# The tail of an encoder layer with experts: last turning moved ahead, pair sums on TensorE, stores by tile and by half

### What does this kernel compute?

```python
def encoder_layer(x, c, ...):
    ...
    h2 = rms_norm(x, norm2_g) * (1 + sc2) + sh2
    x = x + g2 * hier_moe(h2, rg_w, rg_b, re_w, re_b, w_gate, w_up, w_down)
    return x

def hier_moe(h, ...):
    ...
    for e in range(N_EXPERTS):
        he = jax.nn.silu(t @ w_gate[e]) * (t @ w_up[e])
        out = out + dense_w[:, e:e + 1] * (he @ w_down[e])
    ...

def trunk(x, c):
    for l in range(DEPTH):
        x = encoder_layer(x, c, *[p[l] for p in layer_params])
    return rms_norm(x, final_norm_g)
```

### Which lines change?

The last tile's `he` is turned between the two halves of the contraction ahead, into a place of its own (`heT_last`), and ScalarE and VectorE split it ahead of emptying the previous row. The last contraction goes by column halves, into banks 7 and 4; each half of the row is emptied and stored as it is done, the first by SyncE's queue. TensorE then does nine filling matmuls (`keep_clock(FILLING, ...)`, fp32, 128x512, result unused). ScalarE writes eight 128x128 diagonal matrices of the weights over constants no longer needed, and TensorE adds each pair by fp32 products with the diagonals into PSUM; VectorE multiplies the sum from PSUM by the gate. SyncE stores each tile of the result when it is normalised; the last tile is normalised and stored in two column halves. The square root's table is loaded by a small activation ahead of the last splits.

```diff
...
 SPLIT_SLOTS = 2
 PIECE = 1024
 GAINS = 48
+FILLING = 9
 QUAD = 32
 SCRATCH = 4096
...
                      placed_over("half_high1", "mqk", 2048, [P, 4, COLS])[:, :, :],
                      placed_over("half_high2", "rot_pT", 3072, [P, 4, COLS])[:, :, :],
                      placed_over("half_high3", "hm", 0, [P, 4, COLS])[:, :, :]]
+        heT_last = [placed_over("heT_last_high", "rot_pT", 0, [P, KF, P])[:, :, :],
+                    placed_over("heT_last_low", "rot_pT", KF * P, [P, KF, P])[:, :, :]]
+        diagonals = early[:, P:P + 2 * TT * P].rearrange("p (n t) -> p n t", t=P)
         router_w = oTf[:, 1536:1696].rearrange("p (k n) -> p k n", k=KD)
         fgain = g1b[:, 0, :]
         junk = g1b[:, 1, :]
...
+        LAST_BANKS = ((0, 1), (2, 3), (5, 6), (4, 7))
...
             e = expert(last_pair * 2 + 1)
             sp.wait_ge(half_used, half_count(last_pair * 2, DOWN, 1) + 1)
             load_down(e, 1)
+            sp.wait_ge(y_act, last_pair * 2 + 2)
+            sp.dma_start(y_rows[bass.ds((last_pair * 2 + 1) * P, P), 0:COLS], ybuf[:, 1, 0:COLS]
+                         ).then_inc(last_stored, 16)
+            for t in range(TT):
+                r, tt = t // TPR, t % TPR
+                sp.wait_ge(y_ready, t + 1)
+                cols = slice(0, D if t < TT - 1 else COLS)
+                sp.dma_start(y_out[r][0, tt * P:(tt + 1) * P, cols], xbuf[:, t, cols]).then_inc(out_stored, 16)
+            sp.wait_ge(out_stored, 16 * (TT + 1))
         @block.tensor
...
                     mm = pe.transpose(bank_heT[:, k * P:(k + 1) * P], v[:, k, :], ident)
                 mm.then_inc(heT_full, 1)
-            def contract(s, q):
-
-
-                for h in range(2):
+            def contract(s, q, halves=range(2)):
+
+
+                for h in halves:
                     wait_low(s, DOWN, h)
                     n = half_place(q == 0, DOWN, h)
                     w = [half_high[n][:, :, :].rearrange("p a b -> p (a b)").rearrange("p (k n) -> p k n", k=2),
...
             with pe.Fori(2, last_pair + 1) as i:
                 tile_step(i * 2 + -1, 1, i + 1, True)
                 tile_step(i * 2, 0, i + 1, True)
-            tile_step(last_pair * 2 + 1, 1, None, True)
+            pe.wait_ge(silu_done, last_pair * 2 + 1)
+            expand(last_pair * 2 + 1, 1, GATE, True)
+            pe.wait_ge(he_ready, last_pair * 2 + 1)
+            expand(last_pair * 2 + 1, 1, UP)
+            pe.wait_ge(heT_ready, last_pair * 2 + 1)
+            pe.wait_ge(y_act, last_pair * 2)
+            pe.wait_ge(y_dve, last_pair * 2)
+            contract(last_pair * 2 + 1, 0, range(1))
+            pe.wait_ge(he_ready, last_pair * 2 + 2)
+            turn_he(1)
+            contract(last_pair * 2 + 1, 0, range(1, 2))
+
+
             pe.wait_ge(heT_ready, last_pair * 2 + 2)
-            pe.wait_ge(y_act, last_pair * 2 + 1)
-            pe.wait_ge(y_dve, last_pair * 2 + 1)
             for h in range(2):
                 pe.wait_ge(low_dve, last_pair * 12 + (11 + h))
-                n = (2 + h) % 4
-                w = [half_high[n][:, :, :].rearrange("p a b -> p (a b)").rearrange("p (k n) -> p k n", k=2),
-                     low_of(5, h).rearrange("p a b -> p (a b)").rearrange("p (k n) -> p k n", k=2)]
-                for c in range(2):
-                    mm = split_product(psum[:, 5 + c, :], lambda a, k: heT[a][:, 2 * h + k, :],
+            for c in range(2):
+                for h in range(2):
+                    n = (2 + h) % 4
+                    w = [half_high[n][:, :, :].rearrange("p a b -> p (a b)").rearrange("p (k n) -> p k n", k=2),
+                         low_of(5, h).rearrange("p a b -> p (a b)").rearrange("p (k n) -> p k n", k=2)]
+                    mm = split_product(psum[:, (7, 4)[c], :], lambda a, k: heT_last[a][:, 2 * h + k, :],
                                        lambda b, k: w[b][:, k, c * COLS:(c + 1) * COLS], 2,
                                        start=(h == 0), stop=(h == 1))
-                mm.then_inc(half_used, 1)
+                mm.then_inc(y_full, 1)
+
+
+            keep_clock(FILLING, psum[:, 0, :], xbuf[:, 0, 0:COLS])
+            pe.wait_ge(diagonals_ready, 2 * TT)
+            for t in range(TT):
+                if t >= 2:
+                    pe.wait_ge(y_act, last_pair * 2 + (t - 1))
+                    pe.wait_ge(y_dve, last_pair * 2 + (t - 1))
+                for n in range(2):
+                    pe.wait_ge(pair_landed[2 * t + n], 16)
+                    for c in range(2):
+                        mm = pe.matmul(psum[:, LAST_BANKS[t][c], :], diagonals[:, 2 * t + n, :],
+                                       pair[2 * t + n][:, c * COLS:(c + 1) * COLS], start=(n == 0), stop=(n == 1))
+                mm.then_inc(sum_full, 1)
         @block.scalar
...
             def silu(q):
                 act.activation(sg[:, q, :], psum[:, 0, :], ACT.Silu).then_inc(silu_done, 1)
-            def empty_he():
-                act.activation(heT[0], psum[:, 2, :].rearrange("p (k t) -> p k t", k=KF), ACT.Copy
+            def empty_he(out=heT[0]):
+                act.activation(out, psum[:, 2, :].rearrange("p (k t) -> p k t", k=KF), ACT.Copy
                                ).then_inc(heT_high, 1)
             def last_row(s, q, stored):
...
                     act.wait_ge(half_used, half_count(s, UP, 1) + 1)
                     empty_x()
                     high_of(s + 1, 1 - q, UP, 0, fills_next)
+                    last_row(s, 1 - q, stored)
+                    act.wait_ge(heT_full, s + 1)
+                    empty_he()
                 else:
                     last_high(last_pair)
-                last_row(s, 1 - q, stored)
-                if last:
+                    act.activation(small[:, 57:58], eps[:, :], ACT.Sqrt)
+                    act.wait_ge(heT_full, s + 1)
+                    empty_he(heT_last[0])
+                    last_row(s, 1 - q, stored)
                     store_row(s + -1, 1 - q)
-                act.wait_ge(heT_full, s + 1)
-                empty_he()
             def last_high(pairs):
...
                 tile_step(i * 2 + -1, 1, i, i + 1, i + -1)
                 tile_step(i * 2, 0, i, i + 1, i + -1)
             tile_step(last_pair * 2 + 1, 1, last_pair + 1, None, last_pair, last=True)
-            act.wait_ge(half_used, last_pair * 12 + 12)
+            act.wait_ge(top_ready, 1)
+            for t in range(TT):
+                for n in range(2):
+                    act.activation(diagonals[:, 2 * t + n, :], ident, ACT.Copy, scale=topw[:, t, n:n + 1]
+                                   ).then_inc(diagonals_ready, 1)
             act.wait_ge(y_stored[1], last_pair * 16)
-            act.activation(ybuf[:, 1, 0:COLS], psum[:, 5, :], ACT.Copy).then_inc(y_act, 1)
-            act.wait_ge(y_act, last_pair * 2 + 2)
+            act.wait_ge(y_full, 1)
+            act.activation(ybuf[:, 1, 0:COLS], psum[:, 7, :], ACT.Copy).then_inc(y_act, 1)
+            act.wait_ge(y_stored[0], last_pair * 16 + 16)
+            act.activation(small[:, 56:57], eps[:, :], ACT.Copy).then_inc(rows_stored, 1)
             act.wait_ge(y_dve, last_pair * 2 + 2)
-            act.dma_start(y_rows[bass.ds((last_pair * 2 + 1) * P, P), :], ybuf[:, 1, :]).then_inc(y_stored[1], 16)
-            act.wait_ge(y_stored[0], last_pair * 16 + 16)
-            act.wait_ge(y_stored[1], last_pair * 16 + 16)
-            act.activation(small[:, 56:57], eps[:, :], ACT.Copy).then_inc(rows_stored, 1)
-
-
-            def weight_first(t):
-                act.wait_ge(pair_landed[2 * t], 16)
-                act.activation(pair[2 * t], pair[2 * t], ACT.Copy, scale=topw[:, t, 0:1]).then_inc(first_ready, 1)
-
-            weight_first(0)
-            weight_first(1)
+            act.dma_start(y_rows[bass.ds((last_pair * 2 + 1) * P, P), COLS:D], ybuf[:, 1, COLS:D]
+                          ).then_inc(last_stored, 16)
+
             for t in range(TT):
                 act.wait_ge(x2_ready, t + 1)
                 link(act.activation(junk, xbuf[:, t, :], ACT.Square, accum_out=small[:, 48 + t:49 + t]))
                 act.activation(small[:, 52 + t:53 + t], small[:, 48 + t:49 + t], ACT.Sqrt, scale=1.0 / D,
                                bias=eps[:, 0:1]).then_inc(x2_root, 1)
-                if t + 2 < TT:
-                    weight_first(t + 2)
-            for t in range(TT):
-                act.wait_ge(y_ready, t + 1)
-                r, tt = t // TPR, t % TPR
-                act.dma_start(y_out[r][0, tt * P:(tt + 1) * P, :], xbuf[:, t, :]).then_inc(out_stored, 16)
-            act.wait_ge(out_stored, 16 * TT)
+            act.wait_ge(y_ready, TT + 1)
+            act.dma_start(y_out[REQS - 1][0, (TPR - 1) * P:TPR * P, COLS:D], xbuf[:, TT - 1, COLS:D]
+                          ).then_inc(out_stored, 16)
+            act.wait_ge(out_stored, 16 * (TT + 1))
         @block.vector
...
                 link(dve.tensor_scalar(t4, gate_exps[:, 16:20], 1.0, None, ALU.add))
```

(38 more changed lines are left out.)

### Where does the old version spend its time?

The page is one execution under the profiler, slowest core; times in us unless marked ns, Lnnn a source line. Parts: engine busy times, 40 slices in busy tenths (PEclk is TensorE's granted clock), DMA queues, the critical chain, the costliest instruction groups (busy, mean ns, idle before and its releaser), DMA issues.

```text
span 775.8 us, 9948 instructions
## 1 busy us (share of the span) xinstructions
PE 709.9 (92%) x3694; PEld 564.7 (73%) x3694; DVE 518.1 (67%) x655; ACT 401.4 (52%) x488; POOL 172.3 (22%) x107
## 2 busy tenths in 40 slices
PE   3889999999999999999999899999999999999800
PEld 3567677777888788888888577888888888888600
DVE  2635653802545445887128799999999999999537
ACT  4432225223645636323225278777777777777323
POOL 0003233333223132359640100000011000000040
PEclk9999999999999999999998799999999999999965
DMA  9992677758415522575803599999999999994163
GB/s 314 298 284 75 183 235 241 244 161 233 123 28 207 146 82 70 202 221 201 325 0 123 187 419 378 374 405 389 393 410 393 395 405 388 388 392 168 74 230 122
DMA packets 79615, 192.22 MB, mean 248 GB/s; under 512 B 14350, under 2 KB 55574, under 8 KB 73436
## 3 DMA queue, kind: packets, MB, share of 16 engines
q1 hardware_dynamic: 72196, 169.86, 62.1%
q0 software_dynamic: 4272, 11.31, 4.0%
q10 hardware_dynamic: 3112, 10.59, 3.4%
HBM read 179.10 MB, written 16.83 MB: 253 GB/s over the span
## 4 chain that ended last, share of the span: by engine, by line
PE 67%; DVE 11%; issue 10%; ACT 5%; SPq 4%; DMA 2%; POOLq 0%; POOL 0%; DVEq 0%; ACTq 0%
PE psum L819 53%; PE psum L903 2%; ACT xbuf L1443 2%; SPq L671 2%; ACT xbuf L1451 2%; PE psum L1224 2%; PE psum L936 2%; SPq L638 2%; PE psum L1077 1%; DVE moe_low L2241 1%; PE psum L889 1%; DVE xbuf L1874 1%; DVE stat L1879 1%; DMA slot<-ada_w 1%; PE psum L1100 1%
## 5 line engine op out<-in xcount | busy, mean ns | idle before, releaser
L2354 POOL TENSOR_TENSOR low_ring<-front_ring,high_ring 128x1024 fp32r<-128x1024 f32 x49 | 119.4, 2440 | 262.1 <-ACT high_ring L1348 262.1
L1348 ACT ACTIVATE high_ring<-front_ring 128x1024 fp32r<-128x1024 f32 x51 | 53.9, 1056 | 172.7 <-PE psum L819 121.0
L2241 DVE TENSOR_TENSOR moe_low<-front_ring,half_high 128x2048 fp32r<-128x2048 f32 x48 | 109.3, 2290 | 12.5 <-ACT half_high L1532 12.2
L819 PE MATMUL psum<-h_low,high_ring 128*128 128x512 f32 x288 | 107.2, 390 | 0.0
L819 PE MATMUL psum<-half_high,xsT_low 128*128 128x512 f32 x256 | 102.1, 399 | 2.7 <-DVE moe_low L2241 1.4
L819 PE MATMUL psum<-half_high,xsT_high 128*128 128x512 f32 x256 | 100.3, 392 | 0.0
L819 PE MATMUL psum<-moe_low,xsT_high 128*128 128x512 f32 x256 | 100.2, 391 | 0.0
L1532 ACT ACTIVATE half_high<-front_ring 128x2048 fp32r<-128x2048 f32 x48 | 91.7, 1916 | 12.0 <-PE psum L819 9.8
L819 PE MATMUL psum<-h_high,low_ring 128*128 128x512 f32 x224 | 91.2, 407 | 1.2 <-DVE low_ring L1742 1.2
L819 PE MATMUL psum<-h_high,high_ring 128*128 128x512 f32 x224 | 87.4, 390 | 0.0
L2241 DVE TENSOR_TENSOR moe_low<-slots,half_high 128x2048 fp32r<-128x2048 f32 x32 | 73.1, 2287 | 1.0 <-ACT half_high L1532 0.9
(11 more groups left out here) (314 smaller groups left out, 1277.4 us busy)
## 6 DMA issues: line engine op xcount, KB each, us to landing
front_ring<-w_down SPq DMA_DIRECT2D x16, 2048.0 KB, 10.6
front_ring<-w_in SPq DMA_DIRECT2D x34, 512.0 KB, 6.1
xbuf<-ada_w SPq DMA_DIRECT2D x32, 512.0 KB, 4.4
slot<-w_gate SPq DMA_DIRECT2D x8, 2048.0 KB, 10.4
front_ring<-w_up SPq DMA_DIRECT2D x8, 2048.0 KB, 10.4
slots<-w_up SPq DMA_DIRECT2D x8, 2048.0 KB, 10.8
slots<-w_gate SPq DMA_DIRECT2D x8, 2048.0 KB, 10.2
y_rows<-inout ACTq DMA_DIRECT2D x16, 512.0 KB, 10.6
```

Of the source, the lines that this page charges most:

```text
L819: mm = pe.matmul(out, lhs(a, k), rhs(b, k), start=(start and k == 0 and a == 1), stop=(stop and k == count - 1 and (a, b) == (0, 0)))
L1348: act.activation(dst, src.rearrange("p (k n) -> p k n", k=KD), ACT.Copy).then_inc(high_ready, 1)
L2241: dve.tensor_tensor(low_of(slot, h), half_of(slot, h), half_high[place].bitcast(F32), ALU.subtract).then_inc(low_dve, 1)
L2354: pool.tensor_tensor(low, src, high.bitcast(F32), ALU.subtract).then_inc(low_ready, 1)
```

### How long did it take before?

| what | us |
| --- | --- |
| measured, median of 3 (lowest to highest) | 775.78 (775.69 to 776.03) |
| span of the profiled execution | 775.8 |
| contraction ahead of the last: its last matmul starts | 728.30 |
| last turning starts | 728.53 |
| store of the last row issued | 739.71 |
| first of eight gathers issued; the last one | 742.89; 752.23 |
| ScalarE weights the first row of the first pair | 747.23 |
| VectorE: one normalisation (reciprocal, then product) | 0.157, then 1.285 |
| VectorE: last normalisation starts, lasting 1.28 | 769.32 |
| y_rows store of 512 KB, issue to landing | 2.6 |
| result stores of 512 KB, issue to landing (first two; last two) | 3.1; 4.6 |

### Did it help?

The edit saved 0.87% of the run time.

The kernel after takes 768.11 us (median of four runs, 766.61 to 769.60) against 775.90 us before (775.69 to 776.47): a ratio of 0.9913 (95% interval 0.9894 to 0.9931, as with every ratio below), a gain of 7.8 us. The forecast was 768.5 us, with a range from 766 to 773.

A forecast was written before the change was run, and what follows sets the result against it. One thing at a time bounds the tail: last contraction, row store, gather, VectorE's sums. Pairs at 745.4 us, plus 1.7, four times 2.5, three at 1.45 and 3.1, gave 764.7; stores about 3, end near 768. Predicted 768.5 us, range 766 to 773.

The forecast's parts named there:

- The turning ahead: Last contraction in the tail: input ready when the contraction before ends, so 24 matmuls end near 734.7 us, 4.1 us earlier.
- The gathers: Gathers of the pairs after the second half-row's store: one hop less, 4.4 us earlier in all, first pairs at about 745.4.
- An fp32 product of 128x512: TensorE's matmuls for the pair sums: estimated 0.87 us each at full clock, from five that took 7.36 us near 0.59.
- The clock was held likely to stay up: TensorE's clock during the pair sums: continuous work got it back in both earlier stretches, so half clock throughout was held unlikely.
- a gap that costs a few us at half clock: TensorE between fill and pairs: a gap could cost a few us at half clock, with the end near 771 us.
- its slowest case: Half clock through the sums: 16 products at 1.7 us run from 743 to 770, end near 779; slower given 0.05.
- The sum from the first pair to the last product: Tail from pairs at 745.4 us through products, sums, normalisations, last square, root and halves: ends at 764.7, against 770.6.
- three normalisations at 1.45 us: VectorE in the pair sums: three normalisations at 1.45 us each added in line to the chain.
- TensorE's products with the second row of the first pair: Start of the pair sums on TensorE: 1.7 us for the second product after the pairs land at 745.4.
- TensorE's 3.5 us a tile: Pair sums on TensorE: four fp32 matmuls take 3.5 us a tile, just under VectorE's 3.9 us.
- The last stores: Result's stores at the end: about 3 us, where four in line took 5.2 us before.

### Why the prediction came out within its range, and which step missed

The main cause of the gain is that three stages one behind the other, each of which the end waits for, became shorter: no single one is most of it. Putting one part back at a time lengthens the tail, counted from the last product of the gate and up branch to the end of the span, as follows: the late turning by 2.9 us, the sums on ScalarE and VectorE by 2.3 us, the stores at the end by 2.3 us. That makes 7.5 us, against a gain in time of 7.8 us on one chip and 8.4 on another (775.60 to 767.19). By times, beside a kernel that differs from the kernel after only in a wait of SyncE, the same parts cost 4.1, 3.3 and 2.6 us: that each counts is clear, but the two measures of a part differ by up to 1.2 us.

The tails in the traces of before and after differ by 9.1 us (52.6 against 43.5). Most of the rest is the last contraction, which began at half clock in the trace of before (7.1 us) and ran at full clock with the late turning put back alone (5.84 us): 1.3 us that not every execution need pay. That the timed runs of before mostly did not pay it fits their times, and their mean granted clock (0.965 to 0.968, 0.962 in the trace), but was not shown, as only one trace of that kernel is there. The smaller parts were not put back alone: from the start of the last emptying to the first gather the traces have 4.11 us before and 3.73 after, which is what storing the last row by halves with one hop less can have brought; the table of the square root, 1.28 us on ScalarE in the tail before, was not on the chain that ended last.

- The turning ahead was to bring the end of the last contraction from 738.8 to 734.7 us. Its last copy starts at 734.84 us, where it was 738.78: 3.9 us earlier, of which 0.2 lie ahead of the tail. In these two traces the step held: about 2.5 us are the wait for the turned input and 1.3 the clock. With the turning put back alone, the clock stayed up and 2.9 us came back. So the size of this term hangs on the clock of the execution.
- The gathers were to begin 4.4 us earlier: the first moved from 742.89 to 738.57 us, 4.3 us.
- An fp32 product of 128x512 was estimated at 0.87 us at full clock from a stretch at mixed clock. Eight of them (16 records) took 7.03 us of busy time by the timeline, start to start 0.43 us a record: 0.86 us. Right.
- The clock was held likely to stay up during the sums, and it did, at 1.00. With the nine filling matmuls left out it fell to 0.50 while TensorE was idle and the first 16 records took 9.62 us in place of 7.41, 2.1 to 2.3 us on the tail. The prediction named a gap that costs a few us at half clock, and this is that case; its slowest case, half clock through all sums, did not come even there. The Trainium skill, page "TensorE: Matmul & The Clock Gate", section "What's actually happening", says that "the default state is throttled, and activity releases the throttle"; the run without the filling agrees: TensorE was idle from 732 us, the clock was 0.50 from 735 us on, and it was 1.00 again from 746 us, behind work that began at 740.
- The sum from the first pair to the last product missed: it said 764.7 us (its terms make 764.55) and 763.86 was measured. The step that failed is that three normalisations at 1.45 us were put between VectorE's products: the third runs on VectorE from 760.81 us while ScalarE takes the last square from 760.73, so it costs nothing. Against it stand two terms that were too small. TensorE's products with the second row of the first pair, put at 1.7 us, took 2.1 us until VectorE began (745.18 to 747.30). And VectorE then waited 0.85 us, until 750.63, for the second tile's sum, which the prediction put at nothing: TensorE's 3.5 us a tile were held to be just under VectorE's 3.9, but in the first round VectorE has no normalisation to do yet and needs 2.5.
- The last stores were put at about 3 us, after 5.2 before, and took 2.6, from 763.86 to the end of the span at 766.5; with the stores put back whole and last they took 5.1. Two halves of 256 KB landed in 2.2 us each. The Trainium skill, page "DMA: Bandwidth & Descriptors", section "Anatomy of one DMA — SWDGE (gpsimd) path", describes a transfer that GpSimd issues as a fixed part and one that grows with the bytes; the trace agrees with that for these stores, which SyncE and ScalarE issue, as 512 KB took 2.6 us and half of it 2.2.
- The sum gave the end of the span, near 768, and the forecast of 768.5 us was given as a time. The span ended at 766.5 us, 1.5 us earlier, and the time of that execution was 1.86 us above its span. So the number was hit in part by luck: the sum was too long, the step from span to time was left out, and the two misses nearly cancelled. The second came from a profile of before whose span, 775.8 us, happened to equal the timed median; the timed runs of before have spans of 771.1 to 774.5 us with times 1.8 to 2.1 us above them. A theory that SyncE's wait for the stores at the end makes this distance was tried: with that wait taken away the distance stayed at 1.8 to 1.9 us. What makes it stays open.

### What carries over to other kernels?

In a serial tail, add up the stages that the end waits for, each from its own rows, and count nothing for work that runs beside the last chain: VectorE's normalisation of the tile before ran beside ScalarE's square of the last one. An engine that gets work late in a tail wants work until then, if its clock falls while it is idle: nine unused matmuls bought 1.5 us of time and 2.1 to 2.3 us of the tail here. Take gains of one per cent from times of runs, and compare traces from a common event near the change, as the start of this tail alone moved by 3 us between the profiled executions.

### What did the runs show of the hardware?

The same wait of TensorE does not always cost its clock: behind 2.51 us of waiting the last contraction began at 0.50 in the trace of before, and behind 2.61 us it ran at 1.00 with the turning put back. TensorE's fp32 products of 128x512, two records each, ran at 0.86 us apiece one behind the other at a granted clock of 1.00, and VectorE multiplied a sum in two PSUM banks by the gate as fast as before with both in SBUF (1.22 us against 1.225 for 128x1024).
